# A two-layer decoder trunk with product-key experts on one core: a tile-wise first output stage, and each round's expert ranking begun earlier

**Profile.** The page is one execution under the profiler, slowest core; times in us unless marked ns, Lnnn a source line. Parts: engine busy times, 40 slices in busy tenths (PEclk is TensorE's granted clock), DMA queues, the critical chain, the costliest instruction groups (busy, mean ns, idle before and its releaser), DMA issues.

```text
span 3162.5 us, 33144 instructions
## 1 busy us (share of the span) xinstructions
PE 2254.5 (71%) x11320; PEld 1309.5 (41%) x11320; DVE 2256.1 (71%) x6177; ACT 741.8 (23%) x1272; POOL 2182.8 (69%) x2065
## 2 busy tenths in 40 slices
PE   7987787576656887786766789887756665555555
PEld 6766554342212565564412566665512322111111
DVE  7737878766667787888666777787676766677673
ACT  4422222121011433452101334443111110111000
POOL 0006877777777777777777777777777777777774
PEclk9888788787778899998878899998878877777778
DMA  4229999999999999999999999999999999999997
GB/s 159 67 71 359 376 387 405 383 409 409 409 409 405 406 400 403 409 407 401 409 409 409 406 377 408 409 405 381 399 409 409 408 409 406 408 405 405 403 407 288
DMA packets 330985, 1189.17 MB, mean 376 GB/s; under 512 B 36160, under 2 KB 42304, under 8 KB 330560
## 3 DMA queue, kind: packets, MB, share of 16 engines
q0 software_dynamic: 294912, 1073.87, 86.0%
q1 hardware_dynamic: 35904, 113.17, 9.5%
HBM read 1184.80 MB, written 2.10 MB: 375 GB/s over the span
## 4 chain that ended last, share of the span: by engine, by line
POOL 38%; DMA 21%; PE 18%; issue 14%; DVE 6%; ACT 2%; POOLq 0%; SPq 0%; ACTq 0%; DVEq 0%
POOL arena L547 20%; POOL arena L535 18%; DMA arena<-u_tab,cols 16%; PE ps L594 8%; DMA arena<-v_tab,cols 5%; PE ps L658 4%; DVE arena L1877 2%; DVE arena L1978 0%; PE ps L949 0%; PE ps L831 0%; PE ps L671 0%; PE ps L972 0%; PE ps L969 0%; PE ps L673 0%; DVE arena L1991 0%
## 5 line engine op out<-in xcount | busy, mean ns | idle before, releaser
L1877 DVE CUSTOM_DVE_ANT_0 arena<-arena 128x1024 f32<-128x1024 f32 x1024 | 1252.3, 1223 | 705.8 <-DMA arena<-u_tab,cols 702.3
L535 POOL DMA_INDIRECT arena<-u_tab,cols x1024 | 1057.8, 1033 | 598.7 <-issue 299.6
L547 POOL DMA_INDIRECT arena<-v_tab,cols x1024 | 1120.8, 1095 | 354.7 <-issue 288.6
L658 PE MATMUL ps<-arena,scr 128*32 128x512 f32 x4096 | 903.5, 747 | 352.0 <-DMA arena<-v_tab,cols 261.7
L594 PE MATMUL ps<-arena,wring 128*128 128x256 f32 x3200 | 797.0, 405 | 38.9 <-ACT arena L1349 13.8
L594 PEld LDWEIGHTS ps<-arena,wring 128*128 128x128 f32 x3200 | 636.1, 204 | 190.7 <-issue 58.6
L658 PEld LDWEIGHTS ps<-arena,scr 128*32 128x32 f32 x4096 | 157.2, 124 | 885.9 <-DMA arena<-v_tab,cols 503.4
L644 PE MATMUL ps<-sel,scr 128*128 128x16 f32 x128 | 34.9, 352 | 327.5 <-DVE scr L1888 327.5
L644 PEld LDWEIGHTS ps<-sel,scr 128*128 128x128 f32 x128 | 29.5, 285 | 374.2 <-DVE scr L1888 373.7
L1193 ACT ACTIVATE cols<-cols 128x16 f32<-128x16 f32 x64 | 13.8, 216 | 723.7 <-DVE cols L1877 723.6
L1188 ACT ACTIVATE cols<-cols 128x16 f32<-128x16 f32 x64 | 19.7, 308 | 530.9 <-DVE cols L1821 530.6
(11 more groups left out here) (374 smaller groups left out, 2564.7 us busy)
## 6 DMA issues: line engine op xcount, KB each, us to landing
wring<-wall SPq DMA_DIRECT2D x200, 512.0 KB, 6.8
arena<-u_tab,cols POOLq DMA_INDIRECT x1024, 10.4
arena<-v_tab,cols POOLq DMA_INDIRECT x1024, 10.5
h<-xT SPq DMA_DIRECT2D x2, 1024.0 KB, 11.2
arena<-glu_w SPq DMA_DIRECT2D x2, 1024.0 KB
out<-arena SPq DMA_DIRECT2D x4, 512.0 KB, 11.8
arena<-s_b SPq DMA_DIRECT2D x1, 512.0 KB, 8.8
arena<-s_bt SPq DMA_DIRECT2D x1, 512.0 KB, 9.6
```

The costliest lines, as they stand in the source:

```text
L535: pool.indirect_dma_start(out=uring[:, at % NU, :], out_offset=None, in_=u_tab, in_offset=bass.IndirectOffsetOnAxis(ap=ids[g % 2][:, k:k + ...
L547: pool.indirect_dma_start(out=vring[:, at % NV, :], out_offset=None, in_=v_tab, in_offset=bass.IndirectOffsetOnAxis(ap=vids[g % 3][:, k:k ...
L658: mm = pe.matmul(ps[4 + half][32 * j:32 * j + 32, :], wdiag[:, n, :], vring[:, at % NV, T * half:T * half + T], start=(g % PH == 0 and b = ...
L1877: dve.tensor_tensor_reduce(uring[:, at % NU, :], uring[:, at % NU, :], xtok[:, g // PH % 2, :], 1.0, 0.0, ALU.mult, ALU.add, dots[g % 2][: ...
```

**Timings so far.**

| | before |
|---|---|
| time, median of 3 runs | 3163.32 us (3163.19 to 3172.94) |
| profiled execution, own time | 3164.18 us |
| its span | 3162.5 us |
| PE / DVE / POOL / ACT busy | 2254.5 / 2256.1 / 2182.8 / 741.8 us |
| bytes moved, mean rate | 1189.17 MB, 376 GB/s |
| gathers, share of 16 DMA engines' span | 1073.87 MB, 86.0% |

**Task.**

```python
h = x
for layer in range(2):
    hn = rmsnorm(h, norm_mix_w[layer])
    if layer == 0:
        q, f, i, g, u = split(hn @ ev_in_w)
        o_a = hgrn2_mixer(q, f, i, g, lb, gn_w)       # recurrence over tokens, 4 heads
        o_b = s5_mixer(u, ...)                        # y = gelu(ssm(u)); y * sigmoid(y @ glu_w)
        mixed = concat([o_a, o_b]) @ ev_out_w
    else:
        ...                                           # gated DeltaNet, 8 heads
    h = h + mixed
    h = h + peer_ffn(rmsnorm(h, norm_ffn_w[layer]), w_q, sub_keys, u_tab, v_tab)
return rmsnorm(h, norm_out_w)

def peer_ffn(xt, w_q, sub_keys, u_tab, v_tab):        # t tokens, h 8 heads
    q = (xt @ w_q).reshape(t, 8, 2, 128)
    scores = einsum('thcd,ckd->thck', q, sub_keys)
    top_s, top_i = top_k(scores, 16)                  # of 128, for each half key
    sel_s, sel_pos = top_k(top_s[0] + top_s[1], 16)   # of the 256 pairs
    expert_id = top_i[0] * 128 + top_i[1]  at sel_pos
    gate = softmax(sel_s)
    act = gelu(einsum('td,tkd->tk', xt, u_tab[expert_id]))
    return einsum('tk,tkd->td', gate * act, v_tab[expert_id])
```

**Change tried.** Two parts. First, group 0's output stage works by tiles of 128 tokens: the eight weight blocks are held in buffers of their own (`first_w`, four loaded at the start of the queue, four after the S5 constants are built), tile 0 is projected, normed, queried, scored and ranked, and tile 1's matmuls fill TensorE's gaps; tile 1's addition and norm follow on VectorE after the ranking of round 0. The S5 gate product takes its first three quarters before the last states. The second group's input norm is placed later in the prelude. The first gather also waits for the last projection matmul of tile 1, since the rings reuse `first_w`. Second, the ranking of round r+2 is begun in slot 11 of round r, the ids are spread at slot 10.5 instead of 13 (but in round 0), the weights at slot 2 for 2.5 (on VectorE slot 1 for 2), `gates` at 10 for 12, and queries are issued at slot 2 instead of 5, but in rounds 9, 17, ... where they stay at 5.

```diff
+ROUTE_SLOT = 11
...
-    return 16 * ((-2, 10, 30, 46)[gi] + q) + 5
+    r = (-2, 10, 30, 46)[gi] + q
+    return 16 * r + (5 if r % 8 == 1 and r > 8 else 2)
...
+            for c in range(4):
+                sp.dma_start(first_w[c], wall[20 + c]).then_inc(s["first_w"], 16)
             for n in range(NSLOT, len(WEIGHTS)):
+                if n == 14:
+                    sp.wait_ge(s["k0_ready"], 1)
+                    for c in range(4, DC):
+                        sp.dma_start(first_w[c], wall[20 + c]).then_inc(s["first_w"], 16)
...
+                    if g == 0:
+                        pool.wait_ge(s["first_mm"], 4)
...
+            def first_rows(t, half, chunks):
+
+                banks = ((ps[0], ps[1]), (ps[2], ps[4]))[t]
+                for c in chunks:
+                    if half == 0:
+                        pe.wait_ge(s["first_w"], 16 * (4 if c < 4 else DC))
+                    for k in range(4 * half, 4 * half + 4):
+                        mm = pe.matmul(banks[c // 4][:, tl(c % 4)], first_w[c][:, k, :], mix[0][k][:, tl(t)],
+                                       start=(c % 4 == 0 and k == 0), stop=(k == DC - 1), skip_group_check=True)
+                    if half and c % 4 == 3:
+                        mm.then_inc(s["first_mm"], 1)
+
+            def first_sum(t):
+
+                for k in range(DC):
+                    if k % 4 == 0:
+                        pe.wait_ge(s["hsq_ready"], 2 * t + k // 4 + 1)
+                    mm = pe.matmul(ps[(3, 5)[t]][:, 0:P], mean_d[:, :], first_sq2[t][:, k, :], start=(k == 0),
+                                   stop=(k == DC - 1))
+                mm.then_inc(s["hsum"], 1)
+
+            def first_query(t):
+
+                side_free(("q", 0, t - 1))
+                pe.wait_ge(s[("xn_first", "xn_ready")[t]], 1)
+                for c in range(2):
+                    n = WSLOT["q_mm", c]
+                    if t == 0:
+                        pe.wait_ge(w_arrived[n % NSLOT], 16 * (n // NSLOT + 1))
+                    for k in range(DC):
+                        mm = pe.matmul(side[:, GT * c + P * t:GT * c + P * t + P], wring[:, n % NSLOT, k, :],
+                                       xn[:, k, tl(t)], start=(k == 0), stop=(k == DC - 1), skip_group_check=True)
+                    if t:
+                        mm.then_inc(s["q_mm"], 1)
+                if t == 0:
+                    mm.then_inc(s["q_first"], 1)
+
+            def first_scores(t):
+
+                side_free(("sc", 0, t - 1))
+                for j in (2 * t, 2 * t + 1):
+                    mm = pe.matmul(side[:, tl(j)], pq[:, j % 2, tl(t)], keys[:, 0, j % 2, :], start=(j % 2 == 0),
+                                   stop=(j % 2 == 1), skip_group_check=True)
+                mm.then_inc(s["side_mm"], 1)
+
+            def first_glu():
+
+                def part(ks, n):
+
+                    o = ps[(6, 5)[n // 2]][:, GT * (n % 2):GT * (n % 2) + GT]
+                    for k in ks:
+                        mm = pe.matmul(o, glu_w2[0][:, k, P * n:P * n + P], uT[:, k, :], start=(n % 2 + k == 0),
+                                       stop=(k == 3), skip_group_check=True)
+                    return mm
+
+                pe.wait_ge(s["s5_gelu"], 1)
+                pe.wait_ge(s["glu_loaded"], 16)
+                pe.wait_ge(s["root_ready"], 2)
+                for n in (0, 1):
+                    part(range(3), n)
+                yield 1.5
+                pe.wait_ge(s["hg_root"], 4)
+                for n in (2, 3):
+                    part(range(3), n)
+                yield 5
+                pe.wait_ge(s["mixh_ready"], 4)
+                first_rows(0, 0, range(DC))
+                yield 11.5
+                pe.wait_ge(s["s5_gelu"], 2)
+                for n in range(4):
+                    mm = part((3,), n)
+                    if n % 2:
+                        mm.then_inc(s["s5_glu"], 1)
...
-            query(0, 0, 0)
-            query(0, 0, 1)
-            scores(0, 0)
+            pe.wait_ge(s["s5_xy"], ST)
+            first_rows(1, 0, range(3))
+            pe.wait_ge(s["mixu_ready"], 2)
+            first_rows(0, 1, range(DC))
+            first_rows(1, 0, range(3, 6))
+            first_sum(0)
+            first_rows(1, 0, range(6, DC))
+            first_rows(1, 1, range(2))
+            first_query(0)
+            first_scores(0)
+            first_rows(1, 1, range(2, DC))
             to_rows(0, 0)
             to_rows(0, 1)
+            first_sum(1)
+            first_query(1)
+            first_scores(1)
             query(0, 1, 0)
             query(0, 1, 1)
             spread_ids(0)
...
-                    if k == 2.5 and r:
+                    if k == 2 and r:
                         spread_w(r - 1)
...
-                    if k == 13 and r + 1 < ROUNDS:
+                    if k == (13 if r == 0 else 10.5) and r + 1 < ROUNDS:
                         spread_ids(r + 1)
...
+            def first_norm(t):
+
+                for i in range(2):
+                    act.wait_ge(s["out_added"], 2 * t + i + 1)
+                    act.activation(first_sq2[t][:, 4 * i:4 * i + 4, :], h[:, 4 * i:4 * i + 4, tl(t)],
+                                   ACT.Square).then_inc(s["hsq_ready"], 1)
+                act.wait_ge(s["hsum"], t + 1)
+                act.wait_ge(s["hm_ready"], 4)
+                own.link(act.activation(nrt[:, tl(t)], ps[(3, 5)[t]][:, 0:P], ACT.Ln, bias=eps_col))
+                act.activation(nrt[:, tl(t)], nrt[:, tl(t)], ACT.Exp, scale=-0.5).then_inc(s["h_root"], 1)
...
+            def first_added(t):
+
+                banks = ((ps[0], ps[1]), (ps[2], ps[4]))[t]
+                for i in range(2):
+                    dve.wait_ge(s["first_mm"], 2 * t + i + 1)
+                    x = h[:, 4 * i:4 * i + 4, tl(t)]
+                    tt(x, x, tiles4(banks[i][:, :]), ALU.add).then_inc(s["out_added"], 1)
+
+            def first_apply(t):
+
+                dve.wait_ge(s["h_root"], t + 1)
+                dve.wait_ge(s["out_added"], 2 * t + 2)
+                norm_apply(1, nrt[:, tl(t)], h[:, :, tl(t)], xn[:, :, tl(t)],
+                           range(DC)).then_inc(s[("xn_first", "xn_ready")[t]], 1)
...
+            first_added(0)
+            first_apply(0)
             for _ in route(0):
                 pass
+            first_added(1)
+            first_apply(1)
+            nxt = route(1)
             for r in range(ROUNDS + 1):
-                nxt = route(r + 1) if r + 1 < ROUNDS else iter(())
                 for k in range(TOPK):
                     if r < ROUNDS:
                         dot(r, k)
@@ -2080,16 +2230,20 @@
                         value_ids(0)
                     if r and k == 1:
                         weights(r - 1)
-                    if r and k == 2:
+                    if r and k == 1:
                         spread(r - 1)
                     if r and k == 3:
                         diagonals(r - 1)
                     for part in paced:
                         part.upto(TOPK * r + k)
+                    if k == ROUTE_SLOT:
+                        for _ in nxt:
+                            pass
+                        nxt = route(r + 2) if r + 2 < ROUNDS else iter(())
                     next(nxt, None)
                     if k % 2 == 0:
                         next(nxt, None)
-                    if r + 1 < ROUNDS and k == 12:
+                    if r + 1 < ROUNDS and k == 10:
                         gates(r + 1)
                     if r + 1 < ROUNDS and k == 14:
                         value_ids(r + 1)
```

More of the change, by code:

```diff
@@ L140, in out_at @@
 def out_at(gi):
-    return (-62, 126, back_at(0, 3) + 34, back_at(1, 3) + 34)[gi]
+    return (0, 126, back_at(0, 3) + 34, back_at(1, 3) + 34)[gi]
 def out_step(gi):
-    return 1 if gi == 0 else 1.5
+    return 1.5
 def weight_order():
@@ L161, in weight_order @@
                              (28, 84)[gi // 2] + 2 * q + c))
-        for c in range(8):
-            todo.append((out_at(gi) + out_step(gi) * c, 1, "o_mm", 8 * gi + c, (20, 76)[gi // 2] + c))
+        if gi:
+            for c in range(8):
+                todo.append((out_at(gi) + out_step(gi) * c, 1, "o_mm", 8 * (gi - 1) + c, (20, 76)[gi // 2] + c))
     for m in range(2):
@@ L178, in side_order @@
 def side_order():
-    todo = [(-6, "q", 0, 0), (-5, "sc", 0, 0), (-4, "x", 0, 0), (-3, "x", 0, 1), (-2, "q", 0, 1), (-1, "sc", 0, 1)]
+    todo = [(-8, "q", 0, -1), (-7, "sc", 0, -1), (-6, "x", 0, 0), (-5, "x", 0, 1), (-4, "q", 0, 0), (-3, "sc", 0, 0),
+            (-2, "q", 0, 1), (-1, "sc", 0, 1)]
     for gi in range(4):
@@ L287, in trunk @@
         halves = scr[:, :, :].rearrange("p a (b t) -> p (a b) t", b=2)
-        halves1 = region(7296, DC, GT)
+        halves1 = region(0, DC, GT)
+        first_w = [region(9728 + 1024 * c if c < 4 else 17920 + 1024 * c, DC, P) for c in range(DC)]
+        first_sq2 = [region(40200 + 1024 * t, DC, P) for t in range(2)]
```

(94 more changed lines are left out.)

34 lines of the change are left out of this document (16 added, 18 removed).

**Predicted.** The prediction took DMA as the bound once the gathers run, and before that only the chain to the first gather. Its sum was 3163 - 15 (start) - 11 (rounds) = 3137 us, range 3116 to 3154.

**Effect.** New time over old: 0.9973, so close to no change.

| | before | after |
|---|---|---|
| time, median of 16 runs each, taken side by side | 3165.03 us | 3156.73 us (3153.21 to 3163.5) |
| ratio, 95% interval | | 0.9973 [0.9963, 0.9983] |
| profiled execution, own time | 3164.18 us | 3160.56 us |
| its span | 3162.5 us | 3158.8 us |
| PE / DVE / POOL busy | 2254.5 / 2256.1 / 2182.8 us | 2309.5 / 2261.0 / 2175.8 us |

The account below looks back on a forecast made before the run.

Parts of the forecast that it names:

- the start: Work up to and just behind the first gather: net gain 15 us, after 4 us given back.
- the rounds: Ranking a round ahead removes nearly all of GpSimd's 48 us of waits for ids; worth 11 us.
- The path to the first gather: Chain before the first gather gets shorter, so that gather comes near 217 us instead of 236.57.
- two terms: Before the first gather: gate product behind the last state, 4 us less; chain after the S5 half, 35.6 for 51.0 us.
- What is given back behind it: Second tile's addition, root and norm on VectorE delay the first dot product behind the first gather: 4 us back.
- The rival for slower: Early ranking holds VectorE in slot 11 for TensorE's scores: 32 us in 64 rounds, ending at 3180 us; slower 0.04.

**Why the prediction was wrong: the direction held, the size did not.**

The forecast was 3137 us, 15 us from the start and 11 from the rounds, out of 3116 to 3154. Measured were 3156.73 us, 8.3 us (0.27%) less than the kernel before beside it.

**The path to the first gather: right in sum by luck, as two terms miss in opposite directions.** It was put at 217 us, 19 earlier, and came at 215.4, 21 earlier. The projection's part that needs the S5 half begins at 181.66 us plus 12 of the 56 matmuls of that row (12.50 us for 56, so 0.22 us each, 2.7 in all), at 184.3 us for 185.54: 1.2 us earlier where 4 were forecast. The forecast counted the shorter gate product behind the last S5 state, but not that this state itself came 4 us later, at 177.52 us for 173.56. TensorE was busy ahead of it without a gap, with the first three quarters of the gate product and then the first tile's 32 projection matmuls. The chain that ended last, after and then before (L915 is the gate product, L871 the projection, L785 and L766 the last state):

```profile
162.08 8.07 PE ps L915 x24
170.15 7.14 PE ps L871 x64
...
177.52 1.13 PE ps L785 x32
```

```profile
173.56 1.13 PE ps L766 x30
```

From there to the first gather it is 31.1 us where 35.6 were forecast and 51.0 before, mostly since the forecast took 0.29 us for a matmul of 128 columns from four that ran by themselves.

**What is given back behind it: the step that failed, 4 us forecast, about 16 measured.** With the output stage alone, without the new schedule of the ranking, the kernel took 3159.81 us, 5.3 less than before (ratio 0.9985 [0.9973, 0.9997]), of the 21.2 by which the first gather is earlier. The forecast counted one cost behind the first gather, the second tile's norm ahead of the first dot product. That is real, with the dot product at 224.57 us, 9.2 after the first gather (4.7 before). It did not look at what the seventh gather needs. The lead in landed transfers fell from 21.5 to 6.6 us between 0.1 and 0.2 of a round's transfers, since the seventh is of `v_tab`, and the value ids of round 0 are spread on TensorE behind the second tile and the next query, at 239.2 us (238.1 before). With this spreading alone put ahead, the lead at 0.2 was 20.3 us. This is the main cause of the measured outcome: **the change moved the first gather 21 us forward, but not the points that the gathers behind it wait for**. They come from TensorE in program order, and the tile-wise stage only puts the first tile's part ahead of the rest; the whole is hardly shorter (the projection is 29.2 us of TensorE's time, 29.9 before). From 215 to 400 us the DMA engines were busy 0.90 of the time. There were three such points, one behind the other:

- the value ids of round 0. With these alone taken ahead, the wait for them fell from 17.3 to 3.8 us and the time to 3154.92 us, not told apart from 3156.73;
- the scores for round 1's ranking, at which VectorE stopped after one dot product, so that GpSimd waited 14.4 us for a free `u_tab` buffer. With round 1's ranking also held back to slot 5 of round 0, behind the first dot products, 17.3 us of lead were alive at 0.3 of a round (6.4 in the changed kernel), 3.1 at 1.25, and the kernel took 3151.38 us;
- round 1's query at slot 2, which the change itself put in front of the first value sums; these free the value buffers (a wait of 11.5 us). The first value sum was at 302.4 us in the changed kernel, 299.5 before. With the queries also back at slot 5 the first value sum came at 283.1 us, and the kernel took 3139.17 us, 25.4 less than the kernel before (ratio 0.9917 [0.9901, 0.9934]), with the DMA engines busy 0.98 of the time from 215 to 400 us.

Putting the queries back without the two other edits gave 3154.22 us. Each of the two points that were taken alone moved little (1.8 and 2.5 us), since another one held; the held-back ranking was not tried by itself. With all three gone the lead reaches the end. The last edit moves the queries of all rounds, so how much of its 12.2 us (3151.38 to 3139.17) is round 1's query was not separated; but the traces show 13.5 us of difference between the two already at 1.25 rounds. Nor was it tried how much of the 25.4 us is the new schedule of the ranking: the first gather of that kernel is 22.4 us earlier (214.17 us).

The Trainium skill, PSUM — Partial Sum Buffer, section Engine vs sequencer instructions, says that the queues of ScalarE, VectorE and GpSimd are strict FIFO and that matmuls start and complete in program order. This case's traces agree: with the value ids taken ahead, the second dot product stood behind the ranking until 243.4 us though its row was asked for at 217.3, and in the kernel after the 0.29 us matmul for the ids stood behind a 7.17 us query.

**The rounds: mis-sized, 11 us forecast, 2.8 measured for the new schedule alone (3162.33 us, ratio 0.9988 [0.9978, 0.9999]).** The waits for ids did go, as forecast. They had cost little: waits for value buffers, which were forecast to stay as they were, took their place. From 400 to 3060 us GpSimd waited in the kernel before (L535 and L547 gather `u_tab` and `v_tab`, L1855 writes the ids, L1877 is the dot product, L658 the value sum):

```profile
POOL arena L547 <- PE ps L658: 55.8, 71, 4.8
POOL arena L535 <- DVE cols L1855: 47.3, 26, 4.2
POOL arena L535 <- DVE cols L1877: 7.5, 6, 2.9
POOL arena L547 <- DVE cols L1877: 0.2, 1, 0.2
```

and in the kernel after (L550 and L562 the gathers, L2024 the dot product, L677 the value sum):

```profile
POOL arena L562 <- PE ps L677: 103.8, 94, 7.1
POOL arena L550 <- DVE cols L2024: 6.8, 7, 1.5
POOL arena L550 <- PE ps L677: 0.3, 1, 0.3
```

The sums are 110.8 and 110.9 us. That they are so equal is partly chance: in the other six kernels traced the sum was 92 to 111 us, with 402 to 404 GB/s moved in all of them. The windows of this stretch say it directly, before and then after (the last two columns are the DMA share and GB/s):

```profile
400.00:3060.00 2660.00, 1877.09 (x9380) 1041.92 (x9379) 1941.29 (x5206) 611.18 (x1071) 2004.36 (x1894) 0.83 1.02 404
```

```profile
400.00:3060.00 2660.00, 1927.22 (x9328) 1056.86 (x9328) 1946.16 (x5207) 610.57 (x1071) 2003.70 (x1894) 0.84 1.02 403
```

404 against 403 GB/s at a share of 1.02: these two traces show no gain there, and the 2.8 us of the measured times are hardly clear of noise. The forecast had read a stretch at 401 against the best 409 GB/s as time lost to late ids; which cause holds the mean below 409 was not tried.

**The rival for slower did not come.** The forecast allowed for VectorE standing in slot 11 for TensorE's scores, at 1 us a round. VectorE's idle time ahead of the ranking's maxima was 7.8 us over the whole kernel after, and 11.6 before.

**What to carry to other kernels.**

When work is reordered so that the first of many transfers starts sooner, follow the tenth and the hundredth as well: list what each ring's next transfer waits for (ids, a consumer's free buffer, the work that consumer does first) and see at what time each comes, since a gate that did not move takes the lead back. Gates in series hide each other: here two of them removed alone gave 2 us each, and all three together about 17 us over the changed kernel. And where transfers are queued all the time, an issuing engine's wait is worth the change of the stretch's bytes per second, not its own length: compare that rate before and after.

**What the runs showed of the hardware.**

All transfers together, nearly all of them gathers, ran at 409 GB/s in the profile's best slices and at 404 and 403 from 400 to 3060 us in the kernels before and after, on one core alone. The Trainium skill, DMA: Bandwidth & Descriptors, section Specifications, puts the HBM limit of a core at about 358 GB/s and the ceiling of the SBUF ports at 435 GB/s; the measured 409 lies above the first and below the second, so for a core that runs alone the first is not the bound.

A matmul of a 128x128 weight with 128 columns in float32 took 12.50 / 56 = 0.22 us in the tile-wise projection (x112 in 12.50 us), and 0.29 us when four ran by themselves; one of 256 columns took 0.44 (x96 in 20.99 us). The granted clock was 1.00, the level of 2.4 GHz, in both rows. Halving the columns halved the time here, so splitting the projection by tiles added no matmul time: 128 matmuls took 29.2 us in all, and the 64 before 8.86 + 20.99 = 29.9 us, the 8.86 at a granted clock of 0.81.

The first tile's 16 query matmuls of 128 columns took 3.85 us at a granted clock of 1.00, the second tile's 5.75 us at 0.65, a mean of the two levels of 1.2 and 2.4 GHz. TensorE had stood idle for 4.2 us and 4.4 us shortly before the second, between its small groups of matmuls.
